# Alternating norm and split of the FFN input tiles, and turning the result by feature halves with six banks, in a hybrid recurrent decoder step

### Which function is being tuned?

```python
def _conv_ffn(x, conv0, P, i):
    h, conv_new = _causal_conv(x @ P['ffn_w_up'][i], conv0, P['ffn_conv_w'][i])
    y = jax.nn.silu(h[..., D_FF:]) * h[..., :D_FF]
    return y @ P['ffn_w_down'][i], conv_new
...
        x = x + _rmsnorm(out, P['norm_mix_post'][i])
        out, c_new = _conv_ffn(_rmsnorm(x, P['norm_ffn_pre'][i]), fconv0[i], P, i)
        fconv.append(c_new)
        x = x + _rmsnorm(out, P['norm_ffn_post'][i])
    return x, ...
```

### Which lines change?

At each FFN start VectorE does the norm of tile n and the rest of tile n-2 in turns, in place of eight norms and then eight rests. At the end, the turning goes by feature half first: the three token blocks of features 0 to 511 are turned as soon as the first four tiles of X are ready, and those of features 512 to 1023 as soon as the other four are; each of the six pieces has a PSUM bank of its own. ScalarE copies into three staging tiles (the third is `sout`, once the state stores from it are done), and sends each block after its second half, without waiting for a store in between.

```diff
@@ TensorE, after ffn(3)
-            pe.wait_ge(sem("x_ready"), after(pe, "x_ready", 2 * DEPTH * KC))
-            for blk, n in enumerate((P, P, NS)):
-                for q in range(2):
-                    b = 2 * (blk % 2) + q
+            for q in range(2):
+                pe.wait_ge(sem("x_ready"), (2 * DEPTH - 1) * KC + 4 * (q + 1))
+                for blk, n in enumerate((P, P, NS)):
+                    b = 3 * q + blk
                     pe.wait_ge(*freed(b))
                     for i in range(4):
                         mm = turn(bk[b][0:n, i * P:(i + 1) * P], X[:, 4 * q + i, blk * P:blk * P + n], P)
@@ ScalarE, after ffn(3)
-            y = tm[:, :, :]
             hear_conv_out()
-            for blk, n in enumerate((P, P, NS)):
-                g = blk % 2
-                if blk == 2:
-                    act.wait_ge(sem("y_out"), 32)
-                for q in range(2):
+            hear_state_out()
+            stages = (tm[:, 0, :], tm[:, 1, :], sout)
+            rows_out = (OUT["y_prompt"][0][0:P], OUT["y_prompt"][0][P:2 * P], OUT["y_sample"].rearrange("b t f -> (b t) f"))
+            for q in range(2):
+                for blk, n in enumerate((P, P, NS)):
                     act.wait_ge(filled["scalar"], take())
-                    fn(tm[0:n, g, q * 512:(q + 1) * 512], psb()[0:n, :], ACT.Copy).then_inc(drained["scalar"], 1)
+                    fn(stages[blk][0:n, q * 512:(q + 1) * 512], psb()[0:n, :], ACT.Copy).then_inc(drained["scalar"], 1)
                     act.wait_ge(drained["scalar"], n_taken["n"])
-                dst = OUT["y_prompt"][0, blk * P:blk * P + n] if blk < 2 else OUT["y_sample"].rearrange("b t f -> (b t) f")
-                act.dma_start(dst, tm[0:n, g, :]).then_inc(sem("y_out"), 16)
-
+                    if q:
+                        act.dma_start(rows_out[blk], stages[blk][0:n, :]).then_inc(sem("y_out"), 16)
             act.wait_ge(sem("y_out"), 48)
@@ VectorE, ffn(i)
-                pre_norm("ffn_pre", i, "h_to_split")
-                for c in range(KC):
-                    dve.wait_ge(sem("x_hi"), after(dve, "x_hi"))
-                    tt(act3r("H")[:, c, :], H[:, c, :], act3r("A4")[:, c, :], ALU.subtract).then_inc(signal("x_split"), 1)
+                dve.wait_ge(sem("rstd_ready"), after(dve, "rstd_ready"))
+                for step in range(KC + 2):
+                    if step < KC:
+                        stt(H[:, step, :], X[:, step, :], pcol("ffn_pre", i, step), rstd[:, :]).then_inc(signal("h_to_split"), 1)
+                    if step >= 2:
+                        dve.wait_ge(sem("x_hi"), after(dve, "x_hi"))
+                        tt(act3r("H")[:, step - 2, :], H[:, step - 2, :], act3r("A4")[:, step - 2, :],
+                           ALU.subtract).then_inc(signal("x_split"), 1)
                 split_lo(n0 + 1)
```

### What does the profiler show before the change?

One profiled execution on the slowest core, in us unless ns is written; L12 is line 12 of the kernel. 1 busy time (PEld: TensorE's weight loads), 2 busy tenths in 40 slices (PEclk: granted clock), 3 DMA queues, 4 the chain that ended last, 5 costly groups with the idle time before them and its releaser, 6 DMA issues.

```text
span 2281.3 us, 54685 instructions
## 1 busy us (share of the span) xinstructions
PE 2055.3 (90%) x23459; PEld 1891.9 (83%) x23459; DVE 1483.9 (65%) x2211; ACT 974.1 (43%) x1657; POOL 550.4 (24%) x934
## 2 busy tenths in 40 slices
PE   4999988999899787899989797999979899789997
PEld 3898867999778675799979776899958788679997
DVE  4785454896467556499645674898267655549963
ACT  3641134554456303455535434555345411345543
POOL 8000000453023211046201450365000200005520
PEclk9999998999989879899999888999979899989999
DMA  3430122555333323255535253354434101225542
GB/s 97 145 117 23 30 67 76 165 164 163 115 100 123 114 61 90 76 165 166 164 121 159 92 164 120 111 167 158 131 94 152 65 22 32 69 74 167 167 154 79
DMA packets 272112, 257.77 MB, mean 113 GB/s; under 512 B 30708, under 2 KB 267222, under 8 KB 271870
## 3 DMA queue, kind: packets, MB, share of 16 engines
q1 hardware_dynamic: 221472, 219.49, 30.0%
q10 hardware_dynamic: 45870, 20.44, 3.4%
q0 software_dynamic: 4528, 14.33, 2.3%
HBM read 235.69 MB, written 18.54 MB: 111 GB/s over the span
## 4 chain that ended last, share of the span: by engine, by line
PE 53%; DVE 6%; ACT 3%; issue 2%; ACTq 1%; POOL 0%; DMA 0%; DVEq 0%; POOLq 0%
PE wide L537 7%; PE wide L538 7%; PE wide L539 7%; PE bank L537 7%; PE bank L539 6%; PE bank L538 6%; DVE arena L2519 3%; PE wide L548 1%; PE wide L737 1%; DVE arena L2516 1%; PE wide L722 1%; PE wide L734 1%; ACT arena L1744 1%; PE bank L488 1%; PE wide L488 1%
## 5 line engine op out<-in xcount | busy, mean ns | idle before, releaser
L2519 DVE TENSOR_TENSOR w_lo<-ring,w_hi 128x2048 fp32r<-128x2048 f32 (+1 forms) x208 | 477.9, 2299 | 301.0 <-ACT w_hi L1744 298.1
L537 PE MATMUL wide<-arena_rounded,w_hi 128*128 128x288 f32 x1632 | 497.5, 305 | 51.6 <-DVE arena_rounded L2519 35.1
L537 PE MATMUL bank<-arena_rounded,w_hi 128*128 128x288 f32 x1632 | 491.2, 301 | 11.4 <-issue 11.4
L538 PE MATMUL wide<-arena_rounded,w_hi 128*128 128x288 f32 x1632 | 490.4, 300 | 0.0
L539 PE MATMUL wide<-arena_rounded,w_lo 128*128 128x288 f32 x1632 | 488.8, 300 | 0.0
L538 PE MATMUL bank<-arena_rounded,w_hi 128*128 128x288 f32 x1632 | 486.3, 298 | 0.0
L539 PE MATMUL bank<-arena_rounded,w_lo 128*128 128x288 f32 x1632 | 485.1, 297 | 0.0
L1744 ACT ACTIVATE w_hi<-ring 128x2048 fp32r<-128x2048 f32 (+1 forms) x208 | 391.6, 1884 | 141.1 <-PE bank L539 71.4
L537 PEld LDWEIGHTS wide<-arena_rounded,w_hi 128*128 128x128 f32 x1632 | 315.1, 193 | 64.9 <-issue 41.6
L537 PEld LDWEIGHTS bank<-arena_rounded,w_hi 128*128 128x128 f32 x1632 | 311.1, 191 | 12.8 <-issue 11.9
L2516 DVE SCALAR_TENSOR_TENSOR arena<-arena,pv 128x304 f32<-128x304 f32 (+2 forms) x512 | 303.3, 602 | 25.1 <-ACT arena L1744 9.6
(11 more groups left out here) (486 smaller groups left out, 2698.8 us busy)
## 6 DMA issues: line engine op xcount, KB each, us to landing
ring<-in_ffn_w_up SPq DMA_DIRECT2D x88, 1024.0 KB, 5.1
ring<-in_ffn_w_down SPq DMA_DIRECT2D x32, 896.0 KB, 4.7
ring<-in_rwkv_w_rkv SPq DMA_DIRECT2D x24, 1024.0 KB, 5.3
ring<-in_ffn_w_down SPq DMA_DIRECT2D x16, 1024.0 KB, 5.1
ring<-in_gdn_w_in SPq DMA_DIRECT2D x16, 1024.0 KB, 5.7
ring<-in_hgrn_w_in SPq DMA_DIRECT2D x16, 1024.0 KB, 5.4
ring<-in_rwkv_w_o SPq DMA_DIRECT2D x8, 1024.0 KB, 5.1
sraw<-in_state_rwkv_wkv POOLq DMA_DIRECT2D x32, 128.0 KB, 3.1
```

Of the source, the lines that this page charges most:

```text
L537: nc.tensor.matmul(out, wh, xh, start=first, stop=False)
L538: nc.tensor.matmul(out, wh, xl, start=False, stop=False)
L2519: return V.tensor_tensor(out, a, b, op)
```

### How long did it take before?

| what | us |
|---|---|
| median of 3 runs | 2292.86 (2284.8 to 2296.56) |
| the profiled execution's own time | 2283.04 |
| its span in the trace | 2281.3 |
| PE busy | 2055.3 (90%) |
| DVE busy | 1483.9 (65%) |
| ACT busy | 974.1 (43%) |
| mean granted TensorE clock | 0.939 of full speed |

### What was predicted before the run?

Where the change acts, the kernel was taken as bound by short serial stretches with TensorE idle. Savings of 1.8 us (FFN starts) and 4.0 us (end), nearly 6 of 2292.86 us, gave 2287 us, range 2278 to 2295 us.

### What happened to the run time?

| | runs | median us | lowest to highest |
|---|---|---|---|
| before, first comparison | 7 | 2290.14 | 2282.03 to 2296.56 |
| changed, first comparison | 7 | 2276.90 | 2264.82 to 2280.48 |

A forecast was written before the change was run, and what follows sets the result against it.

The forecast's parts named there:

- the base and the width: Whole kernel: nearly 6 us off a base of 2292.86 us, giving 2287 us with a range of 2278 to 2295 us.
- The forecast of a time within 0.5% of the one before: Whole kernel: changed time within 0.5% of the time before, chance 0.83; faster by over 0.5% had 0.12.
- The end: After the last X tile: 2.69 us store wait goes, copies move ahead; saves 4 us, less perhaps half a microsecond.
- The FFN starts: Start of each FFN: TensorE starts earlier, limited by ScalarE's first rounding; 0.45 us saved an FFN, 1.8 us in all.
- The way to the slower side: FFN starts: spaced rests and later `w_lo` starve TensorE, clock low; 4 us an FFN, about 2305 us; over 0.5% slower 0.05.

### Why the prediction missed

**The main cause of the measured outcome.** The change itself saves 4 to 6 us, nearly all at the end: from the last norm's factor to the end the traces show 14.76 us in place of 18.66, and all four FFNs together gave 0.5 us. The 13 us of the first comparison (7 runs a side, ratio 0.9942) did not repeat. Each other measurement gave less: the whole change once more 4.6 us (ratio 0.9980, 0.9958 to 1.0001), the new end alone 4.8 us (0.9979, 0.9957 to 1.0002), the new FFN starts alone about 4 us by the ratio but 0.5 us by the medians (0.9982, 0.9954 to 1.0010, which holds no effect too), and the changed kernel without its token mixers 6.4 us less than the kernel before without them (1010.42 to 1003.98). The other 8 to 9 us are put down to the scatter of the mixers; that is argued from what follows, and no run shows it directly. The same 5,855 matmuls of the first RWKV mixer, ahead of any changed instruction, took 341.94 us at a granted clock of 0.95 and 353.12 us at 0.91 in two executions, and the second mixer took 354.80 and 366.88 us in two executions of the same changed kernel. Without mixers, at 1,004 to 1,010 us, the runs lie 1.2 to 3.2 us apart (4 and 5 runs), where nine whole kernels before lie 29.3 us apart and 35 others 24.6 us. In 35 runs of the kernel before, the ten fastest (2273.39 to 2280.16 us) had a mean granted clock of 0.938 to 0.941, the five slowest (2291.10 to 2298.03 us) 0.928 to 0.933.

**The step that failed: the base and the width.** The prediction set its 6 us against 2292.86 us, a median of three runs, with a range that reached 9 us below the forecast. That median lay in the upper part of the kernel's own scatter: 35 further runs had a median of 2284.31 us, and three of them were slower than 2292.86. The forecast of 2287 us carries that excess, and the measured 2276.9 us lies just under its lower bound of 2278 us. Of the 10.1 us between the two, 8.55 are the excess of the base (2292.86 - 2284.31) and 2.62 come from the changed kernel's first seven runs, whose median lay that much below the 2279.52 us of twelve later ones; the saving, forecast at 5.86 us and 4.79 between the later medians, takes off 1.07. Why the first runs lay high for the one kernel and low for the other is not known. No row of the prediction was about the mixers, which hold the scatter; a saving of 6 us is a quarter of the spread of single runs. The forecast of a time within 0.5% of the one before fell the same way: the first comparison said 0.58% less, its repeat 0.20%.

**The end: right.** The forecast was 4 us, by the lost wait of 2.69 us for a store and by the copies moved ahead of the last X tile, less half a microsecond for stores that land together. The last store was issued 11.90 us after the start of the last step of the last norm's factor, in place of 16.29, or 4.39 us earlier; the program ended 0.49 us later behind that issue (2.86 us in place of 2.37). That leaves 3.90 us (18.66 to 14.76). Where the clock stayed high in the last transposes it was 4.34 and 4.38 us. The stretch itself scatters little in comparison: 18.65 to 19.36 us in four traces with the old end, 14.27 to 14.77 us in four with the new one.

**The FFN starts: right mechanism, wrong size.** The forecast was that TensorE would start 0.45 us earlier in each, limited by ScalarE's late first rounding. That limit is what the trace shows (VectorE idle for 1.89 us until the rounded tile came), but the start came only 0.29 us earlier. The estimate took means of groups of eight for the first tile, 0.35 us for rounding and 0.39 us for the rest, while one of each on its own took 0.44 and 0.46 us: 0.16 us more, as much as was missing.

**And of those 0.29 us half was given back.** The clock before and after, in the fourth FFN: from the norm's factor to TensorE's first matmul, from there to the rise of the clock, and a stretch behind it (length us, TensorE busy and count, granted clock). Before:

```profile
2039.66:2044.30 4.64, 0.04 (x2) 0.84 0.00 0
2044.30:2049.60 5.30, 5.30 (x22) 0.50 0.00 0
2049.60:2053.00 3.40, 3.40 (x28) 1.00 0.00 0
```

After:

```profile
2040.95:2045.30 4.35, 0.04 (x2) 0.86 0.00 0
2045.30:2050.90 5.60, 5.60 (x23) 0.50 0.00 0
2050.90:2054.30 3.40, 3.40 (x28) 0.99 0.00 0
```

The clock rose to 2.4 GHz about 9.9 us behind the start of the factor's last step, before (2049.60 - 2039.66) and after (2050.90 - 2040.95). The earlier start thus only lengthened the time at 1.2 GHz in this FFN, from 5.30 to 5.60 us, and 0.3 us at half speed are worth 0.15 us. Over the whole FFN TensorE's idle time fell by 0.30 us (222.99 - 218.37 = 4.62 to 222.86 - 218.54 = 4.32), and its busy time rose by 0.17 us. The whole FFN became 0.13 us shorter, and over the four of the first pair of traces 0.06 to 0.16 us. The prediction let the start's gain stand in full for the FFN: 1.8 us forecast, 0.5 us found in the first pair of traces. The Trainium skill, page "TensorE: Matmul & The Clock Gate", section "What's actually happening", says that "the default state is throttled, and activity releases the throttle"; this trace agrees, with 0.50 granted behind a wait of 4.35 us and 0.99 once the matmuls had run for a while.

**The way to the slower side** did not happen: rests of the activations 0.83 us apart and a later split of the second weight slab were to leave TensorE short of input. From the first matmul to the rise of the clock TensorE was busy for 5.60 of 5.60 us, and its 4.32 us of idle time in the whole FFN are no more than the wait at the start.

**What stays open.** The intervals of the two comparisons of the whole change overlap (0.9915 to 0.9969 and 0.9958 to 1.0001), and the kernel before lay 0.12% from itself when it was run against itself. A small average effect through the mixers' clock is not ruled out: with the altered FFN starts the second RWKV mixer took 354.80, 366.88 and 366.95 us, without them 364.80, 360.39 and 356.84 us. No direction can be read from three each. The fastest executions hint at such an effect: three of the 31 with altered FFN starts took under 2270 us (2261.39, 2264.82 and 2267.76), and none of 75 without, the fastest of which took 2271.60 us. None of the three was profiled, so it is not shown. Nor was it found what makes a mixer's clock fall in one execution and not in the next. In the traces of the pair without mixers one FFN ran longer at the high clock with the change and was 1.66 us shorter; FFNs so short are as frequent with unaltered starts in the whole traces, two of twelve each, which is too few to exclude a difference.

### What carries over to other kernels?

Before a saving of a few microseconds is forecast or measured, compare the kernel with itself, and take the base from many runs: here single runs spread over 24.6 us of 2284, and a ratio from seven runs a side showed 13 us for a change that gave 4.6 in the repeat. Read such a saving from the stretch of the trace that it acts in (18.66 to 14.76 us), and cut the kernel to those stretches if it must be timed. An earlier first matmul behind a wait may run at the low clock: here it counted for about half (0.13 of 0.29 us), as the clock did not rise earlier too. For the first item of a pipeline take the duration of one instruction by itself (0.44 us here), not the mean of eight back to back (0.35 us).

### What did the runs show of the hardware?

The same instructions of one mixer took 341.94 us at a granted clock of 0.95 and 353.12 us at 0.91 in two executions, with no change in the program ahead of them; TensorE's busy time in them rose from 311.12 to 322.36 us, which is the whole difference. The program ended 2.86 us after the issue of a third store of 128 KB when two stores of 512 KB had been issued 2.07 and 1.03 us before it, and 2.37 us after it when they had been done.
